# The sums of two rope products moved from GpSimd to VectorE in a hybrid decoder layer

## The chip, the cores and the metric

The kernel runs on the eight cores of one Trainium2 chip. Each core runs the same program on its own data: one prompt sequence of 2048 tokens behind 16 meta tokens, and 16 of the 128 running sequences with 4 new tokens each. The metric is the device time in microseconds (us) of the slowest core for one execution.

## The reference, cut to what matters

One decoder layer: RMS norm, an input projection into seven parts, a gated short convolution (3 of the parts), retention with rotary positions (4 of the parts: queries, keys, values, gate), an output projection with a residual, then RMS norm and a SwiGLU feed-forward part with a second residual and a final norm.

```python
def _rope(t, pos):
    ang = pos[:, None] * inv[None, :]
    cos, sin = jnp.cos(ang)[None, :, None, :], jnp.sin(ang)[None, :, None, :]
    t1, t2 = t[..., :half], t[..., half:]
    return jnp.concatenate([t1 * cos - t2 * sin, t1 * sin + t2 * cos], axis=-1)

def _layer(x, pos, conv_buf, ret_state, log_gamma, ...):
    z = _rmsnorm(x, norm1_g) @ w_in
    ...
    qh = _rope(q, pos)
    kh = _rope(k, pos) * (RET_HEAD_DIM ** -0.5)
    o, S_new = _retention(qh, kh, vh, ret_state, log_gamma)
    ...                       # norm of o per head, times silu(g)
    x = x + jnp.concatenate([conv_out, ret_out], axis=-1) @ w_out
    xn = _rmsnorm(x, norm2_g)
    x = x + (jax.nn.silu(xn @ w_gate) * (xn @ w_up)) @ w_down
```

## The kernel before, in words

Each engine has a program of its own, written out by hand, and the engines meet at semaphores: `S[name]` counts how often a step was done, and `w.wait_ge(name, n)` waits until it was done n times. A wait that the same engine has already seen satisfied is not issued again. The order of the instructions on each engine is therefore the order of the code.

The core works through four stages. In the first (lines 439 to 473 on GpSimd, 634 to 647 on TensorE) tokens are normed, transposed and put through the convolution branch. The second is a loop of passes over tiles of 128 tokens, `ORDER`: tile 0 (16 meta tokens), tiles 1 to 8, tile 17 (the 64 sample rows, `SIDX` is 9), tiles 9 to 16. Pass `i` (1 to 17) does the retention of tile `ORDER[i]` and the later steps of the tiles before it: head norm of pass `i-1`, output projection and residual of `i-2`, second norm of `i-3`. The third stage is the product with the gate and up weights, the fourth the down projection. The change lies in the second stage, which the trace shows from about 150 us to 424 us.

In pass `i` TensorE (lines 774 to 804) makes `project` q (line 655, bank 0), `values(i-1)` (667, 683), `state_products(i-1)` (693), `project` k, v and g, the transposes of the queries (709) and of the keys (715), `out_proj` (737), `scores` (727), `norm2_tr` (755), in passes 10 to 17 `sample_products` (764), and `rows_tr(i-1)` (746).

VectorE (1198 to 1230) makes `rope_q(i)`: two products of the queries in bank 0 with cosine and sine rows, into the float32 buffers `t1` and `t2` (1100 and 1102). Then come `centre(i-1)` (1132, 1135), `state_add(i-1)` (1144, 1145), `var2(i-3)` (1185), `rope_k(i)`, which is the same two products for the keys in bank 1, again into `t1` and `t2`, `variance(i-1)` (1151, 1154), `decayed_values(i)` (1123), `normed_rows(i-1)` (1162), `residual` (1170, twice, around the `masked_scores`, 1177), `columns2(i-3)` (1192), and in passes 10 to 17 a sum for one pair of running sequences (1229).

GpSimd (554 to 580) makes `q_sum(i)`: `t1 + t2` into the bfloat16 buffer `qrot` (493; in pass 9 each head is written twice, into `qdup`, 488). Then come `state_decay(i-1)` (506), `rsqrt2(i-3)` (514), `k_sum(i)`: `t1 + t2` into `ktil` (500; `kS` in pass 9), in passes 10 to 17 `key_mask` (541), `gn_rsqrt(i-1)` (520), `gate_scale(i-1)` (528), `gate_gain(i)` (535), and in passes 11 to 17 `sample_decay` (549). `rope_k(i)` may overwrite `t1` and `t2` once `q_sum(i)` is done, and `rope_q(i+1)` once `k_sum(i)` is done.

`normed_rows(i-1)` on VectorE waits for `gate_scale(i-1)` on GpSimd, which waits for `gn_rsqrt(i-1)`, which waits for `variance(i-1)` on VectorE. `project` q of the next pass waits for the first `residual` of this one.

Of the kernel before, what the change touches and what calls it, by code (L numbers as in the profile page):

```python
# [183 lines left out]
def build_nc():  # L184
# [144 lines left out]
    with contextlib.ExitStack() as st:  # L329
# [95 lines left out]
        def pool_prog(e):  # L425
# [55 lines left out]

            def q_sum(i):
                n = rows(ORDER[i])
                w.wait_ge("dve_rq", i)
                w.wait_ge("pe_qtr", i - 1)
                if i == SIDX:

                    e.tensor_tensor(out=qdup[:n, :, :, :],
                                    in0=t1[:n, :].rearrange("p (h e) -> p h e", h=8).unsqueeze(2).to_broadcast([n, 8, 2, 64]),
                                    in1=t2[:n, :].rearrange("p (h e) -> p h e", h=8).unsqueeze(2).to_broadcast([n, 8, 2, 64]),  # L490
                                    op=ALU.add).then_inc(S["pool_q"], 1)
                else:
                    e.tensor_tensor(out=qrot[:n, :], in0=t1[:n, :], in1=t2[:n, :], op=ALU.add).then_inc(S["pool_q"], 1)  # L493

            def k_sum(i):
                n = rows(ORDER[i])
                w.wait_ge("dve_rk", i + 1)
                w.wait_ge("pe_ktr", i - 1)
                w.wait_ge("pe_kv", updates(i - 1) if i else 0)
                e.tensor_tensor(out=(kS if i == SIDX else ktil)[:n, :], in0=t1[:n, :], in1=t2[:n, :],  # L500
                                op=ALU.add).then_inc(S["pool_k"], 1)
# [836 lines left out]
```

## Time and profile before

| | us |
|---|---|
| median of 3 runs | 921.84 |
| lowest and highest of the three | 920.99, 1025.18 |
| the profiled execution's own time | 922.14 |
| its span on the slowest core (core 2), first to last instruction | 920.6 |
| spans of the eight cores | 914.2 to 920.6 |
| busy: TensorE matmuls | 821.1 (89%) |
| busy: VectorE | 389.0 (42%) |
| busy: ScalarE | 244.4 (27%) |
| busy: GpSimd | 233.1 (25%) |

Times in the rows are counted from the start of core 2's span. In the rows PE is TensorE, DVE is VectorE, ACT is ScalarE, POOL is GpSimd; L1100 is line 1100 of the kernel, and `sb_wd` is the memory region in which `t1`, `t2`, `qrot`, `ktil` and most other buffers of the second stage lie.

### The profile page before, as it was taken

Reading aid. Unit: us, or ns where it says so; the run is one execution under the profiler, and the core shown is the slowest. Engines: PE = TensorE matmul, PEld = TensorE weight load, DVE = VectorE, ACT = ScalarE, POOL = GpSimd, SP = SyncE. Lnnn points to the kernel's source line nnn. Section 1 sums busy time; section 2 is a strip of 40 time slices with the busy share of each in tenths; the row PEclk is TensorE's granted clock in tenths of the full one; section 3 lists DMA queues with packets and bytes.
Section 4 is the critical chain, followed back from the end, with each engine's and each line's share of the span. In section 5 each row is a group of like instructions: output and inputs, shape, how many; then the busy total and the mean of one; then the engine's idle time right before and its main releaser. Section 6 shows DMA issues by size and latency. Waiting matters only on the chain.

```text
span 920.6 us, 13847 instructions; the slowest of 8 cores (914.2 to 920.6 us)
## 1 busy us (share of the span) xinstructions
PE 821.1 (89%) x4936; PEld 428.3 (47%) x4936; DVE 389.0 (42%) x610; ACT 244.4 (27%) x418; POOL 233.1 (25%) x269
## 2 busy tenths in 40 slices
PE   1698997898988777877999999999999999999996
PEld 0563443444444434433555555555555554444443
DVE  1464534678776776775322222222222212323232
ACT  2385632234342332342311111111111111011010
POOL 2144323355466577564000000000000000000000
PEclk9999997899999999998999999999999999999999
DMA  9839904111211235320254424343122002332311
GB/s 183 204 115 171 218 19 79 40 47 70 85 61 51 79 87 145 115 70 35 94 139 83 83 55 92 59 79 69 26 43 46 1 1 92 115 115 93 124 70 58
DMA packets 22996, 78.52 MB, mean 85 GB/s; under 512 B 2624, under 2 KB 4416, under 8 KB 22160
## 3 DMA queue, kind: packets, MB, share of 16 engines
q0 software_dynamic: 7376, 27.92, 17.8%
q1 hardware_dynamic: 15120, 49.46, 15.8%
q8 instruction: 41, 0.67, 0.3%
q10 hardware_dynamic: 432, 0.25, 0.1%
q14 instruction: 27, 0.22, 0.1%
HBM read 85.94 MB, written 19.60 MB: 115 GB/s over the span
## 4 chain that ended last, share of the span: by engine, by line
PE 69%; DVE 12%; issue 7%; POOL 6%; DMA 2%; ACT 2%; DVEq 1%; POOLq 0%; SPq 0%; ACTq 0%
PE pb L870 18%; PE pb L826 17%; PE pb L830 17%; PE pb L655 6%; PE pb L627 4%; PE pb L737 4%; DMA sb_X<-xp 2%; DVE sb_wd L1100 2%; DVE sb_wd L1102 2%; POOL sb_wd L500 2%; POOL sb_gst L520 1%; POOL sb_ht L462 1%; DVE sb_X L1170 1%; POOL sb_wd L528 1%; DVE sb_ht L1066 1%
## 5 line engine op out<-in xcount | busy, mean ns | idle before, releaser
L826 PE MATMUL pb<-sb_xt,sb_gu 128*128 128x422 bf16 (+1 forms) x880 | 176.9, 344 | 3.8 <-DVE sb_wd L1229 3.8
L830 PE MATMUL pb<-sb_xt,sb_gu 128*128 128x422 bf16 (+1 forms) x880 | 176.9, 344 | 0.0
L1237 DVE TENSOR_TENSOR sb_ht<-pb,sb_sgate 128x422 bf16<-128x422 f32 (+1 forms) x110 | 65.9, 599 | 248.3 <-PE pb L830 245.8
L870 PE MATMUL pb<-sb_wd,sb_ht 128*128 128x512 bf16 (+1 forms) x748 | 161.7, 379 | 0.0
L655 PE MATMUL pb<-sb_ht,sb_xt 128*128 128x512 bf16 (+2 forms) x560 | 131.5, 389 | 4.7 <-DVE sb_X L1170 2.9
L990 ACT ACTIVATE sb_sgate<-pb 128x422 f32<-128x422 f32 (+1 forms) x110 | 57.6, 524 | 246.6 <-PE pb L826 246.5
L826 PEld LDWEIGHTS pb<-sb_xt,sb_gu 128*128 128x128 bf16 x880 | 85.6, 97 | 76.3 <-issue 5.2
L830 PEld LDWEIGHTS pb<-sb_xt,sb_gu 128*128 128x128 bf16 x880 | 85.9, 98 | 73.1 <-issue 1.6
L870 PEld LDWEIGHTS pb<-sb_wd,sb_ht 128*128 128x128 bf16 (+1 forms) x748 | 73.6, 99 | 87.9 <-issue 0.4
L627 PE MATMUL pb<-sb_xt,sb_wd 128*128 128x512 bf16 (+2 forms) x576 | 96.6, 332 | 17.5 <-DVE sb_xt L1039 12.7
L655 PEld LDWEIGHTS pb<-sb_ht,sb_xt 128*128 128x128 bf16 (+2 forms) x560 | 54.1, 100 | 68.8 <-issue 13.5
L627 PEld LDWEIGHTS pb<-sb_xt,sb_wd 128*128 128x128 bf16 x576 | 53.0, 105 | 56.3 <-issue 20.7
L429 POOL DMA_DIRECT2D sb_gu<-gub x22 | 11.9, 542 | 240.4 <-PE pb L830 240.4
L737 PE MATMUL pb<-sb_ht 128*128 128x512 bf16 (+1 forms) x272 | 64.1, 380 | 0.0
L604 POOL TENSOR_TENSOR sb_stat<-sb_stat,sb_tabs 128x1 f32<-128x1 f32 (+1 forms) x17 | 9.2, 543 | 197.3 <-DVE sb_stat L1274 197.3
L1271 DVE TENSOR_TENSOR sb_X<-sb_X,pb 128x512 f32<-128x512 f32 (+1 forms) x34 | 23.4, 688 | 78.2 <-PE pb L870 78.1
L1015 ACT ACTIVATE sb_sgate<-sb_X 128x1024 bf16<-128x1024 f32 (+1 forms) x17 | 18.0, 1057 | 144.8 <-DVE sb_X L1271 144.8
L1162 DVE TENSOR_TENSOR sb_wd<-sb_wd 128x512 bf16<-128x512 f32 (+1 forms) x17 | 30.7, 1804 | 54.8 <-POOL sb_wd L528 54.8
L493 POOL TENSOR_TENSOR sb_wd<-sb_wd 128x512 bf16<-128x512 f32 x16 | 20.3, 1266 | 77.2 <-DVE sb_wd L1102 77.2
L737 PEld LDWEIGHTS pb<-sb_ht 128*128 128x128 bf16 (+1 forms) x272 | 24.7, 98 | 26.3
L462 POOL TENSOR_TENSOR sb_ht<-sb_ht 128x512 f32<-128x512 f32 (+2 forms) x24 | 22.5, 938 | 37.7 <-ACT sb_ht L908 32.2
L620 PE MATMUL pb<-sb_ident,sb_xs 128*128 128x128 bf16 (+2 forms) x144 | 11.1, 224 | 22.3 <-DVE sb_xs L1032 20.2
(105 smaller groups left out, 758.9 us busy)
## 6 DMA issues: line engine op xcount, KB each, us to landing
sb_X<-xp SPq DMA_DIRECT2D x32, 512.0 KB, 5.0
yp<-sb_X SPq DMA_DIRECT2D x32, 512.0 KB, 2.6
sb_gu<-gub POOLq DMA_DIRECT2D x22, 512.0 KB, 6.2
sb_X<-yp SPq DMA_DIRECT2D x16, 512.0 KB, 3.3
sb_wd<-wdb POOLq DMA_DIRECT2D x11, 512.0 KB, 8.2
sb_ht<-wretb POOLq DMA_DIRECT2D x4, 1024.0 KB, 24.2
sb_wd<-cwb POOLq DMA_DIRECT2D x4, 768.0 KB, 21.5
sb_wd<-srT SPq DMA_DIRECT2D x8, 256.0 KB, 3.7
```

The source lines that it names most:

```text
L462: e.tensor_tensor(out=cacc[:, k % 2, :N], in0=cacc[:, k % 2, :N], in1=cmid[:, k % 2, :N], op=ALU.add).then_inc(S["pool_c1"], 1)
L493: e.tensor_tensor(out=qrot[:n, :], in0=t1[:n, :], in1=t2[:n, :], op=ALU.add).then_inc(S["pool_q"], 1)
L627: ins = e.matmul(PB[CSET[k % 2][br]][:, :c1 - c0], lhsT=CW[:, cc, kc, br * 128:(br + 1) * 128], rhs=XT[:, kc, c0:c1], start=(kc == 0), sto ...
L655: ins = e.matmul(PB[bank][:n, :], lhsT=XT[:, kc, xcol(t):xcol(t) + n], rhs=WRET[:, kc, blk * 512:(blk + 1) * 512], start=(kc == 0), stop=( ...
L737: ins = e.matmul(PB[cb][:n, :], lhsT=MIXT[:, kc, mcol(t):mcol(t) + n], rhs=WOUT[:, kc, cb * 512:(cb + 1) * 512], start=(kc == 0), stop=(kc ...
L826: ins = e.matmul(PB[bg][:, :c1 - c0], lhsT=GU[:, f % 3, kc, 0:128], rhs=XT[:, kc, 16 + c0:16 + c1], start=(kc == 0), stop=(kc == 7))
L830: ins = e.matmul(PB[bu][:, :c1 - c0], lhsT=GU[:, f % 3, kc, 128:256], rhs=XT[:, kc, 16 + c0:16 + c1], start=(kc == 0), stop=(kc == 7))
L870: ins = e.matmul(PB[bk][:n, :], lhsT=HT[:, f, mcol(t):mcol(t) + n], rhs=WD[:, f, cb * 512:(cb + 1) * 512], start=(f == 0), stop=(f == NFF ...
L990: e.activation(out=sgate[:, k % 2, :c1 - c0], in_=PB[gu_banks(k)[0]][:, :c1 - c0], func=AF.Silu).then_inc(S["act_silu"], 1)
L1162: e.tensor_tensor(out=ro[:n, :], in0=cen[:n, :], in1=sg[:n, j % 2, :], op=ALU.mult).then_inc(S["dve_ro"], 1)
L1237: e.tensor_tensor(out=HT[:, f, c0:c1], in0=PB[gu_banks(k)[1]][:, :c1 - c0], in1=sgate[:, k % 2, :c1 - c0], op=ALU.mult).then_inc(S["dve_ht ...
L1271: e.tensor_tensor(out=xr, in0=xr, in1=PB[dn_banks(j)[cb]][:n, :], op=ALU.add).then_inc(S["dve_xd%d" % cb], 1)
```

## The change

`q_sum` and `k_sum` become steps of VectorE, each directly behind its two products. Their semaphores are renamed from `pool_q`, `pool_k` to `dve_qs`, `dve_ks`; who waits for them stays the same. The arithmetic is the same.

```diff
@@ GpSimd's program @@
-            def q_sum(i):
-                ...
-            def k_sum(i):
-                ...
             def key_mask(c):
                 w.wait_ge("pe_skv", c - 1)
-                w.wait_ge("pool_k", SIDX + 1)
+                w.wait_ge("dve_ks", SIDX + 1)
@@
-            k_sum(0)
             for i in range(1, NORD):
-                q_sum(i)
                 if i - 1 != SIDX:
                     state_decay(i - 1)
                 if i >= 4:
                     rsqrt2(i - 3)
-                k_sum(i)
                 if 0 <= i - SIDX - 1 < 8:
                     key_mask(i - SIDX - 1)
@@ TensorE's program: state_products, queries_keys_tr @@
-                w.wait_ge("pool_k", i + 1)
+                w.wait_ge("dve_ks", i + 1)
...
-                w.wait_ge("pool_q", i)
+                w.wait_ge("dve_qs", i)
@@ VectorE's program @@
             def rope_q(i):
-                w.wait_ge("pool_k", i)
+                w.wait_ge("dve_ks", i)
...
             def rope_k(i):
-                w.wait_ge("pool_q", i)
+                w.wait_ge("dve_qs", i)
...
+            def q_sum(i):
+                n = rows(ORDER[i])
+                w.wait_ge("dve_rq", i)
+                w.wait_ge("pe_qtr", i - 1)
+                if i == SIDX:
+                    e.tensor_tensor(out=qdup[:n, :, :, :], ...
+                else:
+                    e.tensor_tensor(out=qrot[:n, :], in0=t1[:n, :], in1=t2[:n, :], op=ALU.add).then_inc(S["dve_qs"], 1)
+
+            def k_sum(i):
+                n = rows(ORDER[i])
+                w.wait_ge("dve_rk", i + 1)
+                w.wait_ge("pe_ktr", i - 1)
+                w.wait_ge("pe_kv", updates(i - 1) if i else 0)
+                e.tensor_tensor(out=(kS if i == SIDX else ktil)[:n, :], in0=t1[:n, :], in1=t2[:n, :],
+                                op=ALU.add).then_inc(S["dve_ks"], 1)
@@
             rope_k(0)
+            k_sum(0)
             decayed_values(0)
             for i in range(1, NORD):
                 rope_q(i)
+                q_sum(i)
@@
                 rope_k(i)
+                k_sum(i)
                 if i >= 2:
                     variance(i - 1)
```

On VectorE, from `rope_q` on, a pass of the second stage (passes 4 to 8 read alike) stands so before:

```order
L1100 TENSOR_TENSOR sb_wd<-pb,sb_wd 128x512
L1102 TENSOR_TENSOR sb_wd<-pb,sb_wd 128x512
L1132 TENSOR_REDUCE sb_gst<-pb 128x8
L1135 SCALAR_TENSOR_TENSOR sb_wd<-sb_gst,pb 128x512
L1144 TENSOR_TENSOR sb_wd<-sb_wd,pb 64x256
L1145 TENSOR_TENSOR sb_wd<-sb_wd,pb 64x256
L1185 TENSOR_SCALAR sb_stat<-sb_stat 128x1
L1100 TENSOR_TENSOR sb_wd<-pb,sb_wd 128x512
L1102 TENSOR_TENSOR sb_wd<-pb,sb_wd 128x512
L1151 TENSOR_REDUCE sb_gst<-sb_wd 128x8
```

The same place on VectorE after the change, where L1076 and L1078 are the rope products, L1104 is `q_sum`, L1111 is `k_sum` and L1148 the reduction that was L1151:

```order
L1076 TENSOR_TENSOR sb_wd<-pb,sb_wd 128x512
L1078 TENSOR_TENSOR sb_wd<-pb,sb_wd 128x512
L1104 TENSOR_TENSOR sb_wd<-sb_wd 128x512
L1129 TENSOR_REDUCE sb_gst<-pb 128x8
L1132 SCALAR_TENSOR_TENSOR sb_wd<-sb_gst,pb 128x512
L1141 TENSOR_TENSOR sb_wd<-sb_wd,pb 64x256
L1142 TENSOR_TENSOR sb_wd<-sb_wd,pb 64x256
L1182 TENSOR_SCALAR sb_stat<-sb_stat 128x1
L1076 TENSOR_TENSOR sb_wd<-pb,sb_wd 128x512
L1078 TENSOR_TENSOR sb_wd<-pb,sb_wd 128x512
L1111 TENSOR_TENSOR sb_wd<-sb_wd 128x512
L1148 TENSOR_REDUCE sb_gst<-sb_wd 128x8
```

Two instructions have come in, each between the products and a step of the head norm. Both read two buffers in SBUF.

On GpSimd, one of the passes 11 to 17 stands so before (L493 is `q_sum`, L500 `k_sum`, L541 `key_mask`, L520 `gn_rsqrt`):

```order
L493 TENSOR_TENSOR sb_wd<-sb_wd 128x512
L506 TENSOR_TENSOR sb_wd<-sb_wd,sb_tabs 128x256
L514 TENSOR_TENSOR sb_stat<-sb_stat,sb_tabs 128x1
L500 TENSOR_TENSOR sb_wd<-sb_wd 128x512
L541 TENSOR_TENSOR sb_ht<-sb_ht,sb_tabs 64x1024
L520 TENSOR_TENSOR sb_gst<-sb_gst,sb_tabs 128x8
L528 TENSOR_TENSOR sb_wd<-sb_wd,sb_gst 128x512
L535 TENSOR_TENSOR sb_wd<-sb_wd 128x512
L549 TENSOR_TENSOR sb_wd<-sb_wd,sb_tabs 128x512
```

The same pass on GpSimd after the change (L485 is `state_decay`, L493 `rsqrt2`, L520 `key_mask`, L499 `gn_rsqrt`):

```order
L485 TENSOR_TENSOR sb_wd<-sb_wd,sb_tabs 128x256
L493 TENSOR_TENSOR sb_stat<-sb_stat,sb_tabs 128x1
L520 TENSOR_TENSOR sb_ht<-sb_ht,sb_tabs 64x1024
L499 TENSOR_TENSOR sb_gst<-sb_gst,sb_tabs 128x8
L507 TENSOR_TENSOR sb_wd<-sb_wd,sb_gst 128x512
L514 TENSOR_TENSOR sb_wd<-sb_wd 128x512
L528 TENSOR_TENSOR sb_wd<-sb_wd,sb_tabs 128x512
```

`key_mask` now stands directly behind `rsqrt2`; the wait that held the engine between them, for the key products of the same pass, is gone with `k_sum`.

## Rows read from the trace of the kernel before

**Rows 1.** Busy time of each engine in two stretches of the second stage

```profile
core 2: us, PE busy (x) PEld busy (x) DVE busy (x) ACT busy (x) POOL busy (x), PEclk, DMA share, GB/s
225.00:250.00 25.00, 21.58 (x152) 10.95 (x150) 19.25 (x30) 10.34 (x16) 14.41 (x14) 1.00 0.19 64
```

**Rows 2.** Timeline of VectorE, one pass (start, us, engine, line, [idle before])

```profile
217.73 1.60 DVE L1162 TENSOR_TENSOR sb_wd<-sb_wd 128x512 bf16<-128x512 f32 x1 [2.61 <-POOL sb_wd L528]
...
224.82 0.69 DVE L1135 SCALAR_TENSOR_TENSOR sb_wd<-sb_gst,pb 128x512 f32<-128x512 f32 x1 [0.17 <-DVE sb_gst L1132]
...
227.09 0.68 DVE L1102 TENSOR_TENSOR sb_wd<-pb,sb_wd 128x512 f32<-128x512 f32 x1
227.69 0.68 DVE L1151 TENSOR_REDUCE sb_gst<-sb_wd 128x8 f32<-128x512 f32 x1
228.47 0.85 DVE L1154 SCALAR_TENSOR_TENSOR sb_gst<-sb_gst,sb_tabs 128x8 f32<-128x8 f32 x1
...
232.53 1.60 DVE L1162 TENSOR_TENSOR sb_wd<-sb_wd 128x512 bf16<-128x512 f32 x1 [2.61 <-POOL sb_wd L528]
```

**Rows 3.** Timeline of GpSimd in the same pass

```profile
227.05 0.56 POOL L514 TENSOR_TENSOR sb_stat<-sb_stat,sb_tabs 128x1 f32<-128x1 f32 x1
228.04 1.26 POOL L500 TENSOR_TENSOR sb_wd<-sb_wd 128x512 bf16<-128x512 f32 x1 [0.43 <-DVE sb_wd L1102]
229.47 1.65 POOL L520 TENSOR_TENSOR sb_gst<-sb_gst,sb_tabs 128x8 f32<-128x8 f32 x1 [0.17 <-DVE sb_gst L1154]
...
232.32 1.27 POOL L535 TENSOR_TENSOR sb_wd<-sb_wd 128x512 f32<-128x512 f32 x1
```

**Rows 4.** Timeline of VectorE, one of the passes 11 to 17

```profile
349.57 1.60 DVE L1162 TENSOR_TENSOR sb_wd<-sb_wd 128x512 bf16<-128x512 f32 x1 [4.25 <-POOL sb_wd L528]
...
358.28 0.42 DVE L1145 TENSOR_TENSOR sb_wd<-sb_wd,pb 64x256 f32<-64x256 f32 x1
...
359.53 0.68 DVE L1102 TENSOR_TENSOR sb_wd<-pb,sb_wd 128x512 f32<-128x512 f32 x1
...
366.62 1.59 DVE L1162 TENSOR_TENSOR sb_wd<-sb_wd 128x512 bf16<-128x512 f32 x1 [4.25 <-POOL sb_wd L528]
```

**Rows 5.** Timeline of GpSimd in that pass

```profile
358.91 0.61 POOL L506 TENSOR_TENSOR sb_wd<-sb_wd,sb_tabs 128x256 f32<-128x256 f32 x1 [0.96 <-DVE sb_wd L1145]
359.48 0.56 POOL L514 TENSOR_TENSOR sb_stat<-sb_stat,sb_tabs 128x1 f32<-128x1 f32 x1
360.48 1.26 POOL L500 TENSOR_TENSOR sb_wd<-sb_wd 128x512 bf16<-128x512 f32 x1 [0.44 <-DVE sb_wd L1102]
361.70 1.89 POOL L541 TENSOR_TENSOR sb_ht<-sb_ht,sb_tabs 64x1024 bf16<-64x1024 bf16 x1
363.55 1.65 POOL L520 TENSOR_TENSOR sb_gst<-sb_gst,sb_tabs 128x8 f32<-128x8 f32 x1
```

**Rows 6.** Timeline of VectorE, two instructions with two SBUF inputs while GpSimd was idle

```profile
102.71 0.75 DVE L1083 SCALAR_TENSOR_TENSOR sb_ht<-sb_ht,sb_par 128x512 f32<-128x512 f32 x1 [0.50 <-POOL sb_ht L462]
...
433.40 0.17 DVE L1154 SCALAR_TENSOR_TENSOR sb_gst<-sb_gst,sb_tabs 128x8 f32<-128x8 f32 x1
```

**Rows 7.** Timeline of VectorE, places in passes 1 and 10 where it waits for TensorE

```profile
161.44 1.29 DVE L1177 TENSOR_TENSOR sb_wd<-pb,sb_tabs 128x512 bf16<-128x512 f32 x2 [3.24 <-PE pb L727]
...
289.45 0.68 DVE L1132 TENSOR_REDUCE sb_gst<-pb 64x8 f32<-64x512 f32 x1 [1.29 <-PE pb L676]
...
291.96 0.68 DVE L1102 TENSOR_TENSOR sb_wd<-pb,sb_wd 128x512 f32<-128x512 f32 x1
```

**Rows 8.** Timeline of GpSimd in pass 10

```profile
291.19 0.56 POOL L514 TENSOR_TENSOR sb_stat<-sb_stat,sb_tabs 128x1 f32<-128x1 f32 x1 [1.27 <-DVE sb_stat L1185]
...
295.92 1.64 POOL L520 TENSOR_TENSOR sb_gst<-sb_gst,sb_tabs 64x8 f32<-64x8 f32 x1
```

**Rows 9.** Who waited for whom, 180 to 500 us (us in total, times, longest)

```profile
PE pb L715 <- POOL sb_wd L500: 19.9, 12, 2.0
```

**Rows 10.** Timeline of TensorE in the pass of rows 4, and behind the loop

```profile
361.89 0.38 PE L715 MATMUL pb<-sb_ident,sb_wd 128*128 128x128 bf16 x4 [2.01 <-POOL sb_wd L500]
...
366.60 0.40 PE L764 MATMUL pb<-sb_wd,sb_ht 64*128 64x64 bf16 x8
...
368.95 1.89 PE L655 MATMUL pb<-sb_ht,sb_xt 128*128 128x512 bf16 x8 [0.21 <-DVE sb_X L1170]
...
423.71 2.97 PE L826 MATMUL pb<-sb_xt,sb_gu 128*128 128x422 bf16 x8 [3.84 <-DVE sb_wd L1229]
...
433.98 1.59 PE L826 MATMUL pb<-sb_xt,sb_gu 128*128 128x422 bf16 x8
```

More of the change, by code:

```diff
@@ L115 @@
     "act_sq2", "act_xs2", "act_silu", "act_ysq",
-    "dve_id", "dve_st1", "dve_xs1", "dve_xt1", "dve_u", "dve_c2", "dve_mix", "dve_rq", "dve_rk", "dve_v",
+    "dve_id", "dve_st1", "dve_xs1", "dve_xt1", "dve_u", "dve_c2", "dve_mix", "dve_rq", "dve_rk", "dve_qs", "dve_ks", "dve_v",
     "dve_gs", "dve_c", "dve_gr", "dve_gv", "dve_ro", "dve_sa", "dve_pt", "dve_xa0", "dve_xa1", "dve_st2", "dve_xt2",
     "dve_qtm", "dve_s0t", "dve_ht", "dve_xd0", "dve_xd1", "dve_stf", "dve_yo",
-    "pool_head", "pool_r1", "pool_c1", "pool_car", "pool_q", "pool_k", "pool_S", "pool_gn", "pool_rsg", "pool_sgg",
+    "pool_head", "pool_r1", "pool_c1", "pool_car", "pool_S", "pool_gn", "pool_rsg", "pool_sgg",
     "pool_r2", "pool_qtm", "pool_km", "pool_So", "pool_rf",
@@ L480, in pool_prog @@
                             in_=woutb[:, 4096 * b:4096 * b + 4096]).then_inc(S["d_wout"], 16)
-            def q_sum(i):
[L483 to L493, printed above, removed]
-            def k_sum(i):
[L496 to L501, printed above, removed]
             def state_decay(i):
@@ L711, in queries_keys_tr @@
                 ins.then_inc(S["pe_qtr"], 1)
-                w.wait_ge("pool_k", i + 1)
+                w.wait_ge("dve_ks", i + 1)
                 kk = kS if i == SIDX else ktil
@@ L1113, in rope_k @@
                 w.wait_ge("d_cs", 16)
-                w.wait_ge("pool_q", i)
+                w.wait_ge("dve_qs", i)
                 rope(i, 1).then_inc(S["dve_rk"], 1)
+            def q_sum(i):
[3 more added lines that the diff above has]
+                if i == SIDX:
+                    e.tensor_tensor(out=qdup[:n, :, :, :],
+                                    in0=t1[:n, :].rearrange("p (h e) -> p h e", h=8).unsqueeze(2).to_broadcast([n, 8, 2, 64]),
+                                    in1=t2[:n, :].rearrange("p (h e) -> p h e", h=8).unsqueeze(2).to_broadcast([n, 8, 2, 64]),
+                                    op=ALU.add).then_inc(S["dve_qs"], 1)
+                else:
[7 more added lines that the diff above has]
+                                op=ALU.add).then_inc(S["dve_ks"], 1)
             def decayed_values(i):
```

## The prediction

> **What bounds the kernel now.** I read the busy shares of the stretches first, then the timelines of single engines through one pass, and last the waits. In the stretch of the second stage TensorE is busy 21.58 of 25 us and VectorE 19.25 [rows 1]. By these shares TensorE would bound the pass. The timelines say otherwise.
>
> Take VectorE in a pass before the sample passes [rows 2]. From the start of `normed_rows` (L1162, 217.73) it works without a gap worth naming until `decayed_values` ends. Then it idles 2.61 us until GpSimd's `gate_scale`, and the next L1162 starts at 232.53. The pass is 14.80 us. The reader is to see the closed circle: L1162 starts, VectorE goes through its list in order to the end of `variance` (L1154, 228.47 + 0.85 = 229.32), GpSimd takes over 0.15 us later with `gn_rsqrt` (229.47) [rows 3], and 232.53 - 229.47 = 3.06 us later the next L1162 starts. Everything in this circle counts in full. TensorE is not in it: it waits for the keys' sum, 19.9 us in 12 waits [rows 9], but nothing of VectorE's list waits for TensorE here.
>
> In passes 11 to 17 the circle is another. L1162 starts at 349.57 and again at 366.62, so the pass is 17.05 us [rows 4]. `gn_rsqrt` starts at 363.55, right behind `key_mask` (361.70 + 1.89), which stands behind `k_sum` (360.48) [rows 5]. Here GpSimd's queue, behind VectorE's key products, sets when `gn_rsqrt` starts.
>
> **One behaviour on which the terms rest.** `variance`'s small L1154 takes 0.85 us in rows 2 and 0.17 us in rows 6 where GpSimd is idle. In rows 2 it ends at 229.32, and GpSimd's `k_sum` ends at 228.04 + 1.26 = 229.30 [rows 3]. L1162 takes 1.60 us and ends at 234.13, that is 0.54 us after GpSimd's `gate_gain` (232.32 + 1.27 = 233.59). Both instructions have two inputs in SBUF, and both end only after a GpSimd instruction that began before them. The other instructions of the list, with one input in SBUF and one in PSUM, or with one input only, keep 0.68 us next to GpSimd. The Trainium skill says the same (SBUF — State Buffer, Who interferes with whom): a VectorE instruction with two SBUF inputs contends with a GpSimd instruction that reads SBUF, and who starts first keeps the port to its end. The moved sums have two SBUF inputs, so this rule speaks against the change wherever GpSimd is at work. If it did not hold, the sums would never be held up, but L1154 would not get shorter either: 8 x 1.70 + 7 x 0.06, about 14 us, against the 13 us below.
>
> **The change part by part.**
>
> *One sum on VectorE, nothing in its way.* The trace before has no such instruction alone. An instruction of 512 columns moves the next start by 0.60 us (L1102 at 227.09, L1151 at 227.69) [rows 2]. The sum must also wait until the engine's own products are written: such a wait costs 0.17 us idle behind the full 0.68 us (L1135, [rows 2]), so 0.25 us more than the 0.60. I take 0.85 us for each sum. From below: 0.60, if the wait is hidden. From above: 1.00, if the sum takes the 0.75 us of the nearest instruction with two SBUF inputs (L1083, [rows 6]) and 0.25 for the wait. Two sums a pass: 1.70 us, from 1.20 to 2.00.
>
> *L1154 loses its wait.* `k_sum` is no longer on GpSimd when L1154 runs: 0.85 becomes 0.17, a gain of 0.68 us. From below nothing is gained, if something else holds it.
>
> *Passes 2 to 9.* Is GpSimd idle when the sums run? `rsqrt2` (L514) starts at 227.05 and moves with `state_add`, which `q_sum` shifts by 0.85: it ends at 228.46. `k_sum` starts at 227.09 + 0.85 for `q_sum` + 0.85 behind the products = 228.79. They miss each other by 0.3 us. So the circle grows by 1.70 - 0.68 = 1.02 us a pass. The handoffs saved (GpSimd's sum of 1.26 us plus 0.43 of waiting) gain TensorE nothing: it gets the keys at 228.79 + 0.68 = 229.47 instead of 229.30. The eight passes are not quite alike (pass 9 writes each head twice, pass 3 has a longer wait in L1154), and I let that even out: 8 x 1.02 = 8.2 us. With the ends above, from 8 x 0.52 = 4.2 to 8 x 2.0 = 16.
>
> *Pass 1* has no head norm, and VectorE waits 3.24 us for TensorE in it [rows 7]: the sums cost nothing. Without this cover they would cost 1.7.
>
> *Pass 10.* `q_sum` lies in the 1.29 us that VectorE waits for TensorE before L1132 [rows 7]: free. GpSimd's `key_mask` no longer waits for the key products. It starts behind `rsqrt2` (291.19 + 0.52 = 291.71, the step between two such starts being 0.52 to 0.57 [rows 5]) and ends at 293.6. `k_sum` is ready at 291.96 + 0.85 = 292.81, is held to 293.6 and ends 0.54 later, at 294.1. L1151 and L1154 add 0.78 and 0.17, the handoff 0.15: `gn_rsqrt` at 295.2 instead of 295.92 [rows 8]. A gain of 0.7 us.
>
> *Passes 11 to 17*, counted from L1162 at 0. Before: L1145 at 8.71, L506 at 9.34, L514 at 9.91, the key product L1102 at 9.96, `gn_rsqrt` at 13.98 [rows 4, 5]. Now `q_sum` shifts the first four by 0.85. `key_mask` follows L514 at 10.76 + 0.54 = 11.30 and runs until 13.19. `k_sum` is ready at 10.81 + 0.85 = 11.66: 0.36 us too late, it is held up and ends at 13.19 + 0.54 = 13.73. L1151 starts at 13.66, L1154 0.78 later, ends 14.61, and `gn_rsqrt` starts at 14.77. That is 0.79 us later than before. 7 x 0.79 = 5.5 us. Should VectorE come first, `key_mask` is held instead and holds L1154 in turn: `gn_rsqrt` at 14.45, a growth of 0.47. From below, with sums of 0.60 and GpSimd's mask early, about 0; from above 0.79 + 0.68 = 1.5 if L1154 keeps its length: 0 to 10 us.
>
> *TensorE in passes 11 to 17* gets the keys at 13.73 + 0.15 = 13.88 instead of 12.32 (361.89) [rows 10]. Its gap before them grows from 2.01 to about 3.6 us. From there it has 5.1 us of work (361.89 to 366.60 + 0.40) and is done at 19.0. It may be as late as about 20.9 before the next `project` q (0.6 us behind, 1.9 us long) ends after the place where VectorE needs it (5.63 + 17.84 = 23.5). So 1.9 us of cover stay, and the later keys cost nothing as long as TensorE keeps its clock.
>
> *Behind the loop* nothing changes. The sum: 8.2 - 0.7 + 5.5 = 13.0 us. The profiled execution took 922.14 us (its span is 920.6, and 1.5 lie around it), so 935.1; the median of the runs shown is 0.3 lower, which gives 934.8. I say 935.0.
>
> **The rivals.**
>
> *TensorE falls to its lower clock in the longer gap.* Behind the loop it waits 3.84 us, and then eight matmuls of L826 take 2.97 us where they take 1.59 later [rows 10]: half speed. The new gap of 3.6 us is close to this one, the old of 2.01 us kept the clock. If 5.6 us run at half speed, 2.8 us of work are lost, 1.9 are covered, and 0.9 us a pass appear on VectorE's list: 13.0 + 7 x 0.93 = 19.5, so 941.4. Against it: 3.6 is less than 3.84, and a shorter slow stretch is covered.
>
> *TensorE's waits are what counts, and the sum comes sooner.* The 19.9 us that it waits for the keys' sum [rows 9] are in the chain of the passes, and VectorE's sum is half as long as GpSimd's 1.26 us. If VectorE had slack for 1.7 us in its 2.61 and 4.25 us of idle time, TensorE's waits would shrink by up to the whole 19.9: 902. This decides if VectorE's idle time is free; it is not, since each idle stretch starts when its own `variance` is done and lasts as long as GpSimd needs for the reply. What speaks for it is only the share of 77% busy.
>
> *The sums cost less than I say.* With the own wait hidden (0.60 a sum) and GpSimd's mask done early: 4.2 - 0.7 + 0, so +3 to +8, 925 to 930.
>
> **How the numbers follow.** Forecast 0.72; lower clock 0.13; TensorE's waits 0.03; cheaper sums 0.12. The range reaches down to the cheaper sums and up to the lower clock: 927 to 942. A measurement of this kernel tells about 2% from no change, here 18.4 us, so the line is at 940.3. Slower by over 2%: the lower clock's 0.13 and 0.02 for dearer sums, 0.15. Faster by over 2%: 0.03. The rest, 0.82, is within 2%.
>
> **What would show it.** In the timeline of the changed kernel: the sums 0.68 us long and 0.17 us behind their products; L1154's successor at 0.17 instead of 0.85 us; passes of 15.8 us before the samples and 17.8 us in them; in passes 11 to 17 a key sum of about 2.1 us that ends 0.54 us after `key_mask`; TensorE's wait for the keys up from 2.0 to 3.6 us there, at the granted clock 1.00. The forecast is wrong if the pass is not 1.0 us longer before the samples, if L1154 stays at 0.85, or if TensorE's clock is below 1.00 in the sample passes.

## The result and the profile after

The changed kernel takes 935.95 us (median of 4 runs, beside 922.32 us of 4 runs of the kernel before). The ratio is 1.0144 with a 95% interval of 1.0115 to 1.0173: slower, clear of noise, and within 2%. One run of each kernel (1053.46 and 1025.18 us) fell in a slower state that comes with a lower clock on one half of the chip, and the ratio leaves it out. The forecast was 935.0. The profiled execution has a span of 933.7 us on its slowest core, core 2 as before, so 13.1 us more than the 920.6 before.

VectorE of the changed kernel in one pass before the samples, from its timeline (start, us, engine and line, shapes, idle time before). L1076 and L1078 are the rope products, L1104 and L1111 the sums, L1148 and L1151 `variance`, L1159 `normed_rows`:

```profile
220.31 1.60 DVE L1159 TENSOR_TENSOR sb_wd<-sb_wd 128x512 bf16<-128x512 f32 x1 [2.58 <-POOL sb_wd L507]
...
225.95 0.68 DVE L1078 TENSOR_TENSOR sb_wd<-pb,sb_wd 128x512 f32<-128x512 f32 x1
226.80 0.69 DVE L1104 TENSOR_TENSOR sb_wd<-sb_wd 128x512 bf16<-128x512 f32 x1 [0.17 <-DVE sb_wd L1078]
...
230.54 0.68 DVE L1078 TENSOR_TENSOR sb_wd<-pb,sb_wd 128x512 f32<-128x512 f32 x1
231.39 0.69 DVE L1111 TENSOR_TENSOR sb_wd<-sb_wd 128x512 bf16<-128x512 f32 x1 [0.17 <-DVE sb_wd L1078]
232.00 0.68 DVE L1148 TENSOR_REDUCE sb_gst<-sb_wd 128x8 f32<-128x512 f32 x1
232.78 0.17 DVE L1151 SCALAR_TENSOR_TENSOR sb_gst<-sb_gst,sb_tabs 128x8 f32<-128x8 f32 x1
...
236.16 1.60 DVE L1159 TENSOR_TENSOR sb_wd<-sb_wd 128x512 bf16<-128x512 f32 x1 [2.58 <-POOL sb_wd L507]
```

Each sum is 0.69 us long, 0.17 us behind its products, and the next instruction starts 0.61 us after the sum does. The small L1151 is down from 0.85 to 0.17 us [rows 2]. The pass is 236.16 - 220.31 = 15.85 us instead of 14.80. GpSimd beside it (L493 is `rsqrt2`, L499 `gn_rsqrt`, L514 `gate_gain`):

```profile
230.49 0.55 POOL L493 TENSOR_TENSOR sb_stat<-sb_stat,sb_tabs 128x1 f32<-128x1 f32 x1
233.09 1.65 POOL L499 TENSOR_TENSOR sb_gst<-sb_gst,sb_tabs 128x8 f32<-128x8 f32 x1 [2.05 <-DVE sb_gst L1151]
...
235.95 1.27 POOL L514 TENSOR_TENSOR sb_wd<-sb_wd 128x512 f32<-128x512 f32 x1
```

`rsqrt2` is over at 231.04, 0.35 us before the keys' sum, and the reply from 233.09 to 236.16 takes 3.07 us, as before [rows 3].

One of the passes 11 to 17, VectorE and then GpSimd (L485 is `state_decay`, L520 `key_mask`), from their timelines:

```profile
378.10 1.60 DVE L1159 TENSOR_TENSOR sb_wd<-sb_wd 128x512 bf16<-128x512 f32 x1 [2.58 <-POOL sb_wd L507]
...
388.93 0.68 DVE L1078 TENSOR_TENSOR sb_wd<-pb,sb_wd 128x512 f32<-128x512 f32 x1
389.79 2.06 DVE L1111 TENSOR_TENSOR sb_wd<-sb_wd 128x512 bf16<-128x512 f32 x1 [0.17 <-DVE sb_wd L1078]
...
392.55 0.17 DVE L1151 SCALAR_TENSOR_TENSOR sb_gst<-sb_gst,sb_tabs 128x8 f32<-128x8 f32 x1
...
395.92 1.60 DVE L1159 TENSOR_TENSOR sb_wd<-sb_wd 128x512 bf16<-128x512 f32 x1 [2.58 <-POOL sb_wd L507]
```

```profile
388.31 0.61 POOL L485 TENSOR_TENSOR sb_wd<-sb_wd,sb_tabs 128x256 f32<-128x256 f32 x1 [7.71 <-DVE sb_wd L1142]
388.88 0.55 POOL L493 TENSOR_TENSOR sb_stat<-sb_stat,sb_tabs 128x1 f32<-128x1 f32 x1
389.41 1.89 POOL L520 TENSOR_TENSOR sb_ht<-sb_ht,sb_tabs 64x1024 bf16<-64x1024 bf16 x1
392.85 1.65 POOL L499 TENSOR_TENSOR sb_gst<-sb_gst,sb_tabs 128x8 f32<-128x8 f32 x1 [1.56 <-DVE sb_gst L1151]
```

The mask starts at 389.41, the keys' sum 0.38 us later. The sum takes 2.06 us and ends at 391.85, 0.55 us after the mask (391.30). The pass is 17.82 us, against 17.05 [rows 4]; `gn_rsqrt` starts 14.75 us after `normed_rows`, against 13.98.

TensorE at the same place (L691 the keys' transposes, L713 `out_proj`), and behind the loop (L802), from its timeline, and its row in the list of waits from 180 to 500 us (total, times, longest):

```profile
391.99 0.58 PE L691 MATMUL pb<-sb_ident,sb_wd 128*128 128x128 bf16 x4 [3.10 <-DVE sb_wd L1111]
392.79 3.19 PE L713 MATMUL pb<-sb_ht 128*128 128x512 bf16 x7 [0.22 <-issue]
...
437.97 2.28 PE L802 MATMUL pb<-sb_xt,sb_gu 128*128 128x422 bf16 x8 [2.88 <-DVE sb_wd L1229]
```

```profile
PE pb L691 <- DVE sb_wd L1111: 29.8, 13, 3.6
```

The wait for the keys has grown from 19.9 to 29.8 us in total [rows 9], and `out_proj` behind it takes 3.19 us for the seven recorded matmuls: TensorE is at its lower clock. The granted clock, by stretches of 2 us of the changed kernel (start and end, then the busy times of PE, its weight loads, VectorE, ScalarE and GpSimd, then the clock):

```profile
292.00:294.00 2.00, 2.00 (x12) 0.76 (x10) 2.00 (x3) 1.15 (x2) 0.00 (x0) 0.50 0.53 215
...
392.00:394.00 2.00, 1.78 (x7) 0.96 (x9) 1.24 (x3) 1.01 (x1) 1.15 (x1) 0.50 0.76 260
```

The number behind GpSimd's is the granted clock as a share of 2.4 GHz: 0.50, that is 1.2 GHz, in pass 10 (in each stretch from 292 to 298) and behind the gap of 3.10 us in the pass above. Where VectorE then waits for TensorE:

```profile
298.29 0.68 DVE L1129 TENSOR_REDUCE sb_gst<-pb 64x8 f32<-64x512 f32 x1 [1.88 <-PE pb L652]
...
402.00 0.69 DVE L1076 TENSOR_TENSOR sb_wd<-pb,sb_wd 128x512 f32<-128x512 f32 x1 [0.37 <-PE pb L631]
```

The distances between the starts of `normed_rows` in the two traces account for the whole difference of the spans:

| stretch | before | after | difference | forecast |
|---|---|---|---|---|
| start to pass 2 | 172.86 | 172.61 | -0.25 | +1.0 |
| passes 3 to 8 | 89.30 | 95.63 | +6.33 | +6.1 |
| pass 9 | 15.02 | 16.37 | +1.35 | +1.0 |
| pass 10 | 21.80 | 22.43 | +0.63 | -0.7 |
| passes 11 to 17 | 118.77 | 124.97 | +6.20 | +5.5 |
| from there to the end | 502.85 | 501.69 | -1.16 | 0 |
| span | 920.6 | 933.7 | +13.1 | +13.0 |

The first line holds 1.2 us of plain variation: the first rope product, ahead of every moved sum, started at 149.95 us before and at 148.75 after. The other cores tell the same in the sum: the mean of the eight spans rose from 916.9 to 930.2 us, by 13.3. They differ in single lines of the table, though, and pass 10 is the plainest. Before, it took 21.78 to 21.97 us on every core. After, it took 22.43 us on cores 2, 3 and 6, 21.76 on core 0, about 21.2 on cores 1 and 4, and 21.02 on cores 5 and 7. Core 5 at the place where core 2 waits 1.88 us, with its granted clock:

```profile
296.15 0.68 DVE L1129 TENSOR_REDUCE sb_gst<-pb 64x8 f32<-64x512 f32 x1 [0.48 <-PE pb L652]
```

```profile
294.00:296.00 2.00, 2.00 (x65) 1.96 (x64) 1.50 (x3) 0.00 (x0) 0.00 (x0) 1.00 0.03 8
```

The program is the same and so is TensorE's gap ahead of that place (3.48 us on core 2, 3.47 on core 5). On core 5 the clock stayed at 1.00.

### The profile page after: what moved, and what is told of

Its sections match the earlier page's. It is cut to its first block, busy times and chain, and to the rows that moved or that the text cites. A ratio compares the mean times of both kernels' runs of the same rounds, so it can differ in the third digit from the quotient of the medians.

```text
span 933.7 us, 13778 instructions; the slowest of 8 cores (926.8 to 933.7 us)
## 1 busy us (share of the span) xinstructions
PE 827.1 (89%) x4883; PEld 431.8 (46%) x4936; DVE 413.0 (44%) x645; ACT 243.2 (26%) x418; POOL 188.1 (20%) x234
## 4 chain that ended last, share of the span: by engine, by line
PE 67%; DVE 16%; issue 8%; POOL 3%; DMA 3%; ACT 2%; DVEq 1%; POOLq 0%; ACTq 0%; SPq 0%
PE pb L846 17%; PE pb L806 17%; PE pb L802 17%; PE pb L713 6%; PE pb L603 4%; PE pb L631 3%; DMA sb_X<-xp 3%; DVE sb_wd L1076 2%; DVE sb_wd L1078 2%; DVE sb_wd L1111 2%; DVE sb_X L1167 2%; POOL sb_ht L462 1%; DVE sb_wd L1174 1%; DVE sb_gst L1129 1%; DVE sb_ht L1042 1%
## 5 line engine op out<-in xcount | busy, mean ns | idle before, releaser
L802 PE MATMUL pb<-sb_xt,sb_gu 128*128 128x422 bf16 (+1 forms) x880 | 176.2, 343 | 2.9 <-DVE sb_wd L1229 2.9
L631 PE MATMUL pb<-sb_ht,sb_xt 128*128 128x512 bf16 (+2 forms) x544 | 128.4, 388 | 5.7 <-DVE sb_X L1167 2.5
L802 PEld LDWEIGHTS pb<-sb_xt,sb_gu 128*128 128x128 bf16 x880 | 85.4, 97 | 74.8 <-issue 3.4
L713 PE MATMUL pb<-sb_ht 128*128 128x512 bf16 (+1 forms) x258 | 71.9, 427 | 1.2 <-issue 0.6
L1159 DVE TENSOR_TENSOR sb_wd<-sb_wd 128x512 bf16<-128x512 f32 (+1 forms) x17 | 30.7, 1808 | 41.2 <-POOL sb_wd L507 41.2
L713 PEld LDWEIGHTS pb<-sb_ht 128*128 128x128 bf16 (+1 forms) x272 | 27.0, 107 | 32.8 <-issue 11.8
L485 POOL TENSOR_TENSOR sb_wd<-sb_wd,sb_tabs 128x256 f32<-128x256 f32 x17 | 10.4, 613 | 127.9 <-DVE sb_wd L1142 119.9
L499 POOL TENSOR_TENSOR sb_gst<-sb_gst,sb_tabs 128x8 f32<-128x8 f32 (+1 forms) x17 | 28.0, 1648 | 37.9 <-DVE sb_gst L1151 37.9
L691 PE MATMUL pb<-sb_ident,sb_wd 128*128 128x128 bf16 x64 | 6.5, 228 | 30.6 <-DVE sb_wd L1111 30.6
```

Of the source, the lines that this page charges most:

```text
L499: e.tensor_tensor(out=gst[:n, j % 2, 24:32], in0=gst[:n, j % 2, 16:24], in1=neghalf[:n, :], op=ALU.pow).then_inc(S["pool_gn"], 1)
L631: ins = e.matmul(PB[bank][:n, :], lhsT=XT[:, kc, xcol(t):xcol(t) + n], rhs=WRET[:, kc, blk * 512:(blk + 1) * 512], start=(kc == 0), stop=( ...
L713: ins = e.matmul(PB[cb][:n, :], lhsT=MIXT[:, kc, mcol(t):mcol(t) + n], rhs=WOUT[:, kc, cb * 512:(cb + 1) * 512], start=(kc == 0), stop=(kc ...
L802: ins = e.matmul(PB[bg][:, :c1 - c0], lhsT=GU[:, f % 3, kc, 0:128], rhs=XT[:, kc, 16 + c0:16 + c1], start=(kc == 0), stop=(kc == 7))
L1159: e.tensor_tensor(out=ro[:n, :], in0=cen[:n, :], in1=sg[:n, j % 2, :], op=ALU.mult).then_inc(S["dve_ro"], 1)
```

## The experiments

The theory: VectorE's list from `normed_rows` to the end of `variance`, plus GpSimd's reply of 3.1 us, closes a circle that sets the pass; a moved sum costs 0.85 us in it; and two instructions, one on each engine, that both read SBUF in the way told of in the prediction hold each other up, which gives 0.68 us back in the early passes and takes it in the sample passes. The rivals: each sum costs half of the whole; TensorE or its clock sets the pass.

**Only the queries' sum on VectorE.**

```diff
             for i in range(1, NORD):
                 if i - 1 != SIDX: state_decay(i - 1)
                 if i >= 4: rsqrt2(i - 3)
+                k_sum(i)              # on GpSimd, as before
...                                     # k_sum(0) and the semaphores go with it
                 rope_q(i)
                 q_sum(i)              # on VectorE
...
                 rope_k(i)
-                k_sum(i)
```

> Only the queries' sum is on VectorE, the keys' sum stays on GpSimd. My theory (VectorE's list from normed_rows to variance plus GpSimd's reply is a closed circle; the small instruction at the end of variance is held by GpSimd's keys' sum): the sum costs 0.85 us a pass and that small instruction stays at 0.85 us, so passes 2 to 9 grow by 0.85 (15.65 us), pass 10 by 0, passes 11 to 17 by 0.85 (17.9 us) since both of the things that GpSimd's queue waits for shift: about +12.8 us, 935. Rival A (each moved sum costs half of the whole): +6.8 us, 929. Rival B (TensorE's wait for the keys is what counts): nothing gained or lost, 922.

Measured: 934.9 us, ratio 1.0158 (1.0141 to 1.0175), some 14.6 us over the kernel before beside it (920.28), where 12.8 were expected. From its timeline of VectorE (L1153 ends `variance`, L1161 is `normed_rows`):

```profile
233.75 1.60 DVE L1161 TENSOR_TENSOR sb_wd<-sb_wd 128x512 bf16<-128x512 f32 x1 [2.61 <-POOL sb_wd L515]
...
245.37 0.85 DVE L1153 SCALAR_TENSOR_TENSOR sb_gst<-sb_gst,sb_tabs 128x8 f32<-128x8 f32 x1
249.43 1.60 DVE L1161 TENSOR_TENSOR sb_wd<-sb_wd 128x512 bf16<-128x512 f32 x1 [2.61 <-POOL sb_wd L515]
```

The pass is 15.68 us (15.65 expected), L1153 stays at 0.85, and the sample passes take 17.91. One of the two sums alone costs as much as both. The rival of equal halves falls, and so does the one that TensorE's wait is what counts.

**Only the keys' sum on VectorE.**

```diff
             for i in range(1, NORD):
+                q_sum(i)              # on GpSimd, as before
                 if i - 1 != SIDX: state_decay(i - 1)
...
                 rope_q(i)
-                q_sum(i)
...
                 rope_k(i)
                 k_sum(i)              # on VectorE
```

> Only the keys' sum is on VectorE, the queries' sum stays on GpSimd. My theory: 0.85 for the sum less 0.68 for the small instruction of variance, which is no longer held: +0.17 us in passes 2 to 9 (14.98 us); in passes 11 to 17 key_mask starts earlier and the head norm's reply is asked for 13.9 us after normed_rows instead of 14.0: 17.0 us a pass; pass 10 between -0.7 and +0.6: in all about 0 to +2 us, 923. Rival A (each moved sum costs half of the whole): +6.8 us, 929. If the small instruction is not held by the port but by anything else, it stays at 0.85 us and the kernel takes +6 us or more.

Measured: 920.62 us, ratio 0.9993 (0.9982 to 1.0004): no difference. Its VectorE:

```profile
217.85 1.60 DVE L1160 TENSOR_TENSOR sb_wd<-sb_wd 128x512 bf16<-128x512 f32 x1 [2.58 <-POOL sb_wd L520]
...
229.47 0.17 DVE L1152 SCALAR_TENSOR_TENSOR sb_gst<-sb_gst,sb_tabs 128x8 f32<-128x8 f32 x1
232.85 1.60 DVE L1160 TENSOR_TENSOR sb_wd<-sb_wd 128x512 bf16<-128x512 f32 x1 [2.58 <-POOL sb_wd L520]
```

15.00 us a pass, and 16.95 in the sample passes. In the loop the keys' sum all but pays for itself: it costs 0.85 us and takes away what held the small instruction behind it for 0.68. That the whole is equal has a second reason. In this trace the loop is still 1.1 us longer than before (246.03 against 244.89 from the first `normed_rows` to the last of the loop), and what follows is 2.8 us shorter (500.0 against 502.85): TensorE waits 2.92 us ahead of the gate weights and does its first eight matmuls there in 1.59 us, where it took 2.97 behind 3.84 us of waiting [rows 10].

**The changed kernel with the mask out of the way.** Seven of the eight masks need nothing of their own pass, and go to its start.

```diff
             for i in range(1, NORD):
+                if 1 <= i - SIDX - 1 < 8:
+                    key_mask(i - SIDX - 1)
                 if i - 1 != SIDX:
                     state_decay(i - 1)
...
-                if 0 <= i - SIDX - 1 < 8:
-                    key_mask(i - SIDX - 1)
+                if i == SIDX + 1:
+                    key_mask(0)
```

> The changed kernel, with seven of the eight key_mask steps of GpSimd moved to the start of their pass. My theory: in passes 11 to 17 the keys' sum on VectorE is no longer held (2.06 us becomes 0.69), and gn_rsqrt is asked for 1.4 us sooner: 16.4 us a pass instead of 17.85, in all -10 us against the changed kernel, 926. Rival (those passes are set by TensorE at its lower clock, or the long sum is slow by itself): the keys' sum stays at 2 us or the pass stays near 17.8 us, 934 to 936.

Measured: 925.15 us, ratio 1.0055 (1.0039 to 1.0071). L1113 is the keys' sum, L1161 `normed_rows`:

```profile
389.71 1.60 DVE L1161 TENSOR_TENSOR sb_wd<-sb_wd 128x512 bf16<-128x512 f32 x1 [2.58 <-POOL sb_wd L507]
...
401.39 0.69 DVE L1113 TENSOR_TENSOR sb_wd<-sb_wd 128x512 bf16<-128x512 f32 x1 [0.17 <-DVE sb_wd L1080]
...
406.16 1.60 DVE L1161 TENSOR_TENSOR sb_wd<-sb_wd 128x512 bf16<-128x512 f32 x1 [2.58 <-POOL sb_wd L507]
```

The sum is 0.69 us instead of 2.06, the pass 16.45 instead of 17.82. So the sum was held by `key_mask`, and not slow by itself.

**The kernel before with the same edit**, both sums on GpSimd (the diff is the same).

> The kernel before, with the same seven key_mask steps moved to the start of their pass; both sums on GpSimd. My theory: gn_rsqrt no longer stands behind key_mask, and the pass of 17.05 us becomes 15.4 us: -11 us, 911; against the run with both sums on VectorE and the mask early this leaves the change alone: 9 passes' worth of 1.0 us in each of 16 passes, 15 to 16 us between the two. Rival (the mask is hidden behind something else, as TensorE's own work): the pass stays above 16.5 us, 918 or more.

Measured: 909.84 us, ratio 0.9882 (0.9865 to 0.9900).

```profile
393.35 1.60 DVE L1164 TENSOR_TENSOR sb_wd<-sb_wd 128x512 bf16<-128x512 f32 x1 [2.61 <-POOL sb_wd L528]
...
408.76 1.59 DVE L1164 TENSOR_TENSOR sb_wd<-sb_wd 128x512 bf16<-128x512 f32 x1 [2.61 <-POOL sb_wd L528]
```

15.41 us, as expected. Between this run and the one above lies the change alone, without the mask. It costs 1.05 us in an early pass (15.85 against 14.80) and 1.04 in a sample pass (16.45 against 15.41). The medians are 15.3 us apart, but of the distance of the two traces 2.5 us lie behind the loop, so 15.3 is not sixteen times the price of a pass.

**TensorE's gaps filled.** Transposes that write the same values again, in the changed kernel, so that the clock stays up: nine more rounds in passes 11 to 17, seven in pass 9.

```diff
+                if i > SIDX + 1:
+                    for r in range(9):
+                        for hp in range(4):
+                            ins = e.transpose(out=pq[:, hp * 128:hp * 128 + n], ...)   # the queries again
...
-                for kc in range(8):
-                    ins = e.transpose(out=pv[:, kc, :n], ...)
+                for r in range(8 if j == SIDX - 3 else 1):
+                    for kc in range(8):
+                        ins = e.transpose(out=pv[:, kc, :n], ...)
```

> The changed kernel, with TensorE's idle gaps filled by repeats of transposes that write the same values again: nine more rounds of the queries' transposes in passes 11 to 17 (2.0 us in a gap of 3.0 to 3.6 us), and seven more rounds of the second norm's transposes in pass 9 (3.1 us in the gap before the long normed_rows). Theory: the granted clock stays at 1.00 there, pass 10 loses the 1.2 us that it waits longer for TensorE, and the two of the passes 11 to 17 that take 18.1 and 18.3 us come down to 17.8: -1.5 to -2.5 us against the changed kernel. Rival (the lower clock is covered everywhere and costs nothing): no difference. If the repeats run into the work behind them, it gets slower.

Beside it on the same chip ran the changed kernel again:

> The changed kernel unaltered, to stand beside the kernel that fills TensorE's gaps: 936 us, ratio 1.014 to 1.017.

Measured: 934.37 us with the gaps filled and 934.68 us without, ratios 1.0111 (1.0042 to 1.0180) and 1.0116 (1.0032 to 1.0199): no difference in the whole. The traces show two that cancel. In the loop, VectorE, and behind it TensorE (L808 is the first product with the gate weights):

```profile
283.30 5.61 DVE L1165 TENSOR_TENSOR sb_wd<-sb_wd 128x512 bf16<-128x512 f32 x1 [2.59 <-POOL sb_wd L507]
...
295.57 0.68 DVE L1135 TENSOR_REDUCE sb_gst<-pb 64x8 f32<-64x512 f32 x1 [0.48 <-PE pb L652]
...
304.32 1.60 DVE L1165 TENSOR_TENSOR sb_wd<-sb_wd 64x512 bf16<-64x512 f32 x1 [2.56 <-POOL sb_wd L507]
...
434.81 2.97 PE L808 MATMUL pb<-sb_xt,sb_gu 128*128 128x422 bf16 x8 [3.85 <-DVE sb_wd L1235]
```

Pass 10 takes 21.02 us instead of 22.42 (1.4 less), with the granted clock at 1.00 from 284 us on and 0.48 us of waiting instead of 1.88; from the first `normed_rows` to the last the loop is 1.8 us shorter. But TensorE, no longer late at the end of the loop, then waits 3.85 us instead of 2.92, and its first eight matmuls take 2.97 us instead of 2.10. From the last `normed_rows` to the end it is 1.2 us longer. The rival that the clock costs nothing is wrong for pass 10; in the sum of this run it looks right, since the loss in the loop and the gain behind it cancel.

**The hold-up by itself.** In passes 2 to 8 of the changed kernel GpSimd gets one more instruction, which starts when the keys' sum is done and whose result nobody uses: a sum of SBUF data, or a memset.

```diff
                     rsqrt2(i - 3)
+                if 2 <= i < SIDX:
+                    w.wait_ge("dve_ks", i + 1)
+                    w.wait_ge("d_gain", 16)
+                    e.tensor_tensor(out=dmy[:, 0:512], in0=gainr[:, :], in1=gainr[:, :], op=ALU.add)
+                    # in the second kernel: e.memset(dmy[:, :], 0.0)
```

> The changed kernel, with one more instruction on GpSimd in passes 2 to 8: a 128x512 sum of one SBUF buffer with itself into an unused one, started when the keys' sum of VectorE is done. Port theory: it starts before the small instruction at the end of variance and holds it to its own end, so that instruction goes from 0.17 to about 0.7 us, while the reduction beside it (one SBUF input) stays at 0.68. Rival (that instruction is fast since it no longer waits for a semaphore or for GpSimd's result): it stays at 0.17 us.

> The same, but the added GpSimd instruction is a memset of 128x600 bfloat16 that reads nothing. Port theory with the skill's rule that only a GpSimd instruction that reads SBUF contends with two SBUF inputs on VectorE: the small instruction stays at 0.17 us, whenever the memset runs beside it. Rival (any GpSimd instruction at work holds it): it ends with the memset.

Each was run once, 936.57 and 935.17 us. GpSimd and VectorE of the first (L542 is the added instruction, L1153 and L1156 are `variance`):

```profile
235.38 1.04 POOL L542 TENSOR_TENSOR sb_dmy<-sb_wd 128x512 bf16<-128x512 f32 x1 [1.19 <-DVE sb_wd L1116]
```

```profile
235.16 0.68 DVE L1153 TENSOR_REDUCE sb_gst<-sb_wd 128x8 f32<-128x512 f32 x1
235.94 0.50 DVE L1156 SCALAR_TENSOR_TENSOR sb_gst<-sb_gst,sb_tabs 128x8 f32<-128x8 f32 x1
```

L1156 goes to 0.50 us and ends at 236.44, with the added sum (236.42), and the early pass grows from 15.85 to 16.20 us. The reduction beside it keeps 0.68. I had expected about 0.7 since I took 1.27 us for the added sum, which took 1.04. In the second kernel the memset was over before it could tell anything (231.98 + 0.60 = 232.58, while L1156 started at 232.56), so whether a GpSimd instruction that only writes holds VectorE up is left open.

**Two versions that go on from the mask.** `gate_gain` stands before `normed_rows` on GpSimd and holds it for 0.9 us. It is needed one pass later, and moves behind the queries' sum of the next pass.

```diff
                 q_sum(i)
+                if i >= 2:
+                    gate_gain(i - 1)
                 if i - 1 != SIDX:
                     state_decay(i - 1)
...
-                gate_gain(i)
```

> Both sums on GpSimd, the seven masks early, and gate_gain(i) moved from the end of pass i to the place behind the queries' sum of pass i+1, so that it no longer stands before normed_rows at the port. Theory: normed_rows takes 0.69 instead of 1.60 us in passes 2 to 9; VectorE's circle would be 13.9 us, but TensorE's own (from project q through the keys' sum back to project q) is about 14.1 and takes over: -5 us against the kernel with only the masks early, 904 to 906. In passes 11 to 17 sample_decay now stands at the port instead and normed_rows stays near 1.4 us. Rival (normed_rows is slow by itself, or TensorE already bounds the pass): 909 to 910.

> The same as the kernel with the masks early and gate_gain moved, but with the keys' sum on VectorE. Theory: VectorE's circle is 0.17 us longer (14.06), TensorE's is about 0.6 us shorter (13.5), so VectorE's takes over: equal within 1 us, 903 to 906. If a sum on VectorE always costs 0.85 us a pass: +12 us against the other.

Measured: 900.91 us with both sums on GpSimd, ratio 0.9752 (0.9684 to 0.9820), and 903.37 us with the keys' sum on VectorE, ratio 0.9768 (0.9685 to 0.9850), beside 922.69 for the kernel before: both faster, clear of noise, though the intervals leave open if by more than 2%. The first, then the second:

```profile
213.47 0.69 DVE L1166 TENSOR_TENSOR sb_wd<-sb_wd 128x512 bf16<-128x512 f32 x1 [2.61 <-POOL sb_wd L528]
...
227.38 0.69 DVE L1166 TENSOR_TENSOR sb_wd<-sb_wd 128x512 bf16<-128x512 f32 x1 [2.61 <-POOL sb_wd L528]
...
351.62 1.37 DVE L1166 TENSOR_TENSOR sb_wd<-sb_wd 128x512 bf16<-128x512 f32 x1 [2.61 <-POOL sb_wd L528]
```

```profile
216.55 0.69 DVE L1164 TENSOR_TENSOR sb_wd<-sb_wd 128x512 bf16<-128x512 f32 x1 [2.58 <-POOL sb_wd L520]
...
230.64 0.69 DVE L1164 TENSOR_TENSOR sb_wd<-sb_wd 128x512 bf16<-128x512 f32 x1 [2.58 <-POOL sb_wd L520]
```

`normed_rows` takes 0.69 instead of 1.60 us, and the pass 13.91 us, what VectorE's circle gives (14.80 - 0.91 = 13.89). My 14.1 us for a circle of TensorE was wrong: it did not take over. The keys' sum on VectorE makes the pass 14.09, 0.18 more, the same price as in the run with the keys' sum alone. The first of the two beats both kernels of this case.

## Why the prediction came out right, point by point

**What bounds the pass.** Right, and shown from several sides: every run has the early pass that VectorE's list plus the reply gives, though TensorE has the larger busy share.

| kernel | early pass | sample pass | us |
|---|---|---|---|
| before | 14.80 | 17.05 | 922.32 |
| both sums on VectorE | 15.85 | 17.82 | 935.95 |
| queries' sum only | 15.68 | 17.91 | 934.9 |
| keys' sum only | 15.00 | 16.95 | 920.62 |
| both, mask early | 15.85 | 16.45 | 925.15 |
| none, mask early | 14.80 | 15.41 | 909.84 |
| none, mask early, gain moved | 13.91 | 15.18 | 900.91 |
| keys' sum, mask early, gain moved | 14.09 | 15.36 | 903.37 |

The kernel before took 920.28 us beside the third to the sixth of these, and 922.69 beside the last two.

**One sum on VectorE, 0.85 us.** Right: the sum starts 0.85 us after its product where the next instruction stood 0.60 after it, and 0.61 later the next one starts, so 0.25 + 0.61 = 0.86 us. The trace before had no such instruction alone; the value taken between 0.60 and 1.00 was built from two rows and held.

**L1154 loses its wait, 0.68 us.** Right: 0.17 us in the changed kernel. The two runs with one sum moved show that it hangs on the keys' sum alone, and the run with an added GpSimd sum brings part of it back.

**Passes 2 to 9, 8 x 1.02.** Right in size: 15.85 - 14.80 = 1.05 in an even pass. Pass 3 grew by 0.74 and pass 7 by 1.41. Pass 9 was 1.35, not 1.02: its query sum writes 1024 columns and takes 1.22 us, which I had let even out.

**Pass 10, -0.7.** Wrong: +0.63 on the slowest core. This is the step that failed. The working dealt with `key_mask` and the keys' sum, and took as given that TensorE would run as before. It was at its lower clock from 292 to at least 298 us, and VectorE waited 1.88 us for it behind the queries' sum. With TensorE's gaps filled, pass 10 is 1.4 us shorter, and on cores 5 and 7 of the changed kernel itself, where the clock stayed at 1.00, it took 21.02 us: the clock is the cause. With it up, pass 10 is 0.78 us shorter than before, so what the step said of `key_mask` and the sums held.

**Passes 11 to 17, 7 x 0.79.** Right in mechanism and nearly in size: five of the seven grew by 0.77 to 0.80 us. The other two, passes 14 and 16, took 18.11 and 18.27 us. Pass 16 waited 0.37 us for TensorE at the lower clock (402.00), which is gone with the gaps filled. Pass 14 started `state_decay` 0.3 us late, in that run too; why, is open.

**TensorE keeps its clock in its new gap.** Wrong, and by the prediction's own list of signs its forecast of the sample passes failed here. The gap was 3.57 us in passes 11 and 12, as forecast, and 2.35 to 3.32 in the five behind them. The clock stayed at 1.00 in pass 11 and fell to 0.50 in the other six. The rival had its condition, but not its price: it supposed 5.6 us at half speed and 0.9 us a pass behind 1.9 us of cover. In pass 12 the clock was back at 1.00 from 344 us, 5 us after the gap, and VectorE did not wait at all; only pass 16 paid, 0.37 us.

**Behind the loop, nothing.** On core 2 it gained 1.2 us. TensorE is late at the end of the last pass, where its clock was low too, and so waits 2.88 us before the first product with the gate weights instead of 3.84 [rows 10], and that takes 2.28 us instead of 2.97. The run with the gaps filled has 3.85 and 2.97 again, and so have cores 0 and 7 of the changed kernel (3.84 and 2.97). It is no fixed gain of the change.

**The sum.** That it came within a microsecond of the measured time is in part luck. Pass 10 (1.3), the sample passes (0.7), pass 9 (0.35) and passes 3 to 8 (0.2) came out some 2.6 us above their terms; the variation at the start (1.2) and the gain behind the loop (1.2) took 2.4 us off again.

**The rule of the Trainium skill** (SBUF — State Buffer, Who interferes with whom) held for an instruction of VectorE with two SBUF inputs against one of GpSimd that reads SBUF: the later waits for the end of the earlier, as L1111 does beside `key_mask`, L1154 in the kernel before [rows 2, 3] and L1156 beside the added sum. Where two GpSimd instructions follow each other, the rows show both outcomes. In the sample passes L1159 got in between `gate_gain` (L514) and `sample_decay` (L528) and kept its 1.60 us. In pass 9 it stood 5.60 us, to 0.55 us behind the end of GpSimd's product of the sample queries (L549, 285.62 + 4.04), though that product started 1.0 us after L1159 (284.61). Why that one went first is open.

## What to carry to other kernels

Find the circle first: if an engine's list plus one reply gives the length of a pass, an instruction added to that list costs its start-to-start distance, and a busier engine beside it is no argument. Before moving work between VectorE and GpSimd, look for each instruction with two SBUF inputs that ends with one of the other engine, or about 0.54 us behind it: it is held, and its owner's order is the cheaper thing to change. Here the move cost 13.6 us, and taking two GpSimd steps out of the way, with the sums left where they were, gained about 21.
